# Other yield weights in the HGRN part of a woven decoder layer

### Which function is being tuned?

```python
def _layer(x, ...):
    h = _rmsnorm(x, norm_mix_g)
    u = jnp.einsum('btd,dc->btc', h, w_in)          # columns [HGRN2 q,f,i,g | RWKV-7 ... | branch gates]
    ...
    o_a, s_a_new = _hgrn2_branch(u_a, lb, hgrn_norm_w, s_a)
    o_b, s_b_new = _rwkv7_branch(u_b, u_b_prev, s_b, ...)
    y_a = o_a.astype(x.dtype) @ w_a_out
    y_b = o_b.astype(x.dtype) @ w_b_out
    x = x + (sigmoid(u_g[..., :D_MODEL]) * y_a + sigmoid(u_g[..., D_MODEL:]) * y_b) @ w_out
    h2 = _rmsnorm(x, norm_mlp_g)
    x = x + jnp.square(jax.nn.relu(h2 @ w_up)) @ w_down
    return x, ...

def _hgrn2_branch(u_a, lb, hgrn_norm_w, s0):
    q, fz, i, g = jnp.split(uf, 4, axis=-1)
    logf = jnp.log(lbh + (1.0 - lbh) * jax.nn.sigmoid(fz))
    k = (1.0 - lbh) * jax.nn.sigmoid(-fz)
    q = jax.nn.silu(q)
    o, S = _gla_chunked(q, k, i, logf, s0)           # chunks of 64, state 128x128, 4 heads
    o = o * lax.rsqrt(mean(o * o) + HGRN_NORM_EPS) * hgrn_norm_w * jax.nn.silu(g)
    return o, S
```

### Which lines change?

Only weights of yields change, in the same way in the three generators of the HGRN part (PE, ACT, DVE): 1.5 becomes 1.0 in the 12 projection steps, 1.2 becomes 1.9 in the 5 value steps, and 1.0 becomes 1.2 in the 23 yields of the transposes, the chunk steps, the mean square and the output norm. No instruction is added or removed.

```diff
@@ pe_hgrn
                 m.then_inc(*inc(("f_mm", "q_mm", "g_mm")[p], b, j))
-                yield 1.5
+                yield 1.0
...
                     m.then_inc(*inc("v_mm", b, j))
-                yield 1.2
+                yield 1.9
...
                 m.then_inc(*inc("kt_tr", b, i))
                 if i % 2:
-                    yield
+                    yield 1.2
...
                         m.then_inc(*inc("su_mm", 8 * b + 2 * i + ci))
-                yield
+                yield 1.2
...
                         if ci == 0:
                             m.then_inc(*inc("po_half", b, i))
-                            yield
+                            yield 1.2
                     m.then_inc(*inc("po_mm", b, i))
-                    yield
+                    yield 1.2
...
             m.then_inc(*inc("ms_mm", b))
-            yield
+            yield 1.2
...
                 e.matmul(pst[K.rb[i % 2]][:, 0:4 * r], spread8(i), B.rs8[0:8, 0:4 * r], start=True, stop=True).then_inc(*inc("rb_mm", b, i))
-                yield
+                yield 1.2
```

### Where does the old version spend its time?

One profiled execution on the slowest core, in us unless ns is written; L12 is line 12 of the kernel. 1 busy time (PEld: TensorE's weight loads), 2 busy tenths in 40 slices (PEclk: granted clock), 3 DMA queues, 4 the chain that ended last, 5 costly groups with the idle time before them and its releaser, 6 DMA issues.

```text
span 1803.3 us, 33348 instructions; the slowest of 8 cores (1790.6 to 1803.3 us)
## 1 busy us (share of the span) xinstructions
PE 1461.6 (81%) x13248; PEld 739.6 (41%) x13424; DVE 843.9 (47%) x1517; ACT 725.9 (40%) x1340; POOL 47.6 (3%) x92
## 2 busy tenths in 40 slices
PE   3667577788979788889889789879797888898994
PEld 2322466643433344424433345334343454344442
DVE  2456752534275734343457444352657344443232
ACT  3635555124366323343556234333664243324021
POOL 1000000000000000010000000000000000100000
PEclk9767555568989899989979899979898999898997
DMA  9965711145983457553413132344211131442231
GB/s 196 188 189 133 178 48 19 25 123 134 200 214 117 124 134 165 153 184 111 149 47 119 47 118 72 117 144 165 77 71 59 61 118 60 160 147 94 94 140 53
DMA packets 60837, 214.15 MB, mean 119 GB/s; under 512 B 20624, under 2 KB 29200, under 8 KB 44176
## 3 DMA queue, kind: packets, MB, share of 16 engines
q1 hardware_dynamic: 44384, 126.19, 20.6%
q0 software_dynamic: 12272, 58.56, 16.0%
q10 hardware_dynamic: 4032, 27.26, 4.4%
HBM read 198.13 MB, written 48.44 MB: 137 GB/s over the span
## 4 chain that ended last, share of the span: by engine, by line
PE 64%; DVE 16%; ACT 9%; issue 7%; DMA 2%; DVEq 0%; SPq 0%; ACTq 0%; POOL 0%; POOLq 0%
PE ps L1205 13%; PE ps L1189 11%; PE ps L1155 9%; PE ps L735 5%; PE ps L849 4%; PE ps L1167 3%; PE ps L946 2%; PE ps L1077 1%; PE ps L827 1%; PE ps L818 1%; PE ps L934 1%; PE ps L922 1%; DMA sb_xring<-wbfx 1%; PE ps L1023 1%; PE ps L1012 1%
## 5 line engine op out<-in xcount | busy, mean ns | idle before, releaser
L1189 PE MATMUL ps<-sb_hT,sb_yring 128*128 128x512 bf16 x972 | 253.2, 403 | 8.1 <-issue 5.9
L1205 PE MATMUL ps<-sb_yring,sb_ary 128*128 128x512 bf16 x964 | 229.9, 383 | 14.2 <-issue 7.7
L1868 DVE TENSOR_TENSOR sb_ary<-sb_ary 128x512 bf16<-128x512 f32 x128 | 87.9, 689 | 140.9 <-ACT sb_ary L1530 140.9
L1530 ACT ACTIVATE sb_ary<-ps 128x512 f32<-128x512 f32 x128 | 76.1, 597 | 186.6 <-PE ps L1189 186.3
L1189 PEld LDWEIGHTS ps<-sb_hT,sb_yring 128*128 128x128 bf16 x1024 | 95.9, 102 | 123.8 <-issue 37.4
L1205 PEld LDWEIGHTS ps<-sb_yring,sb_ary 128*128 128x128 bf16 x1024 | 93.7, 98 | 116.0 <-issue 17.1
L1155 PE MATMUL ps<-sb_hT,sb_yring 128*128 128x512 bf16 x499 | 127.3, 397 | 6.9 <-DVE sb_oT L1772 4.0
L1842 DVE SCALAR_TENSOR_TENSOR sb_ary<-sb_ary,ps 128x512 f32<-128x512 f32 x64 | 44.0, 688 | 186.8 <-PE ps L1155 184.9
L1879 DVE TENSOR_TENSOR sb_ary<-sb_ary,ps 128x512 f32<-128x512 f32 x64 | 44.0, 688 | 138.8 <-PE ps L1205 138.8
L1737 DVE TENSOR_TENSOR sb_arx<-ps,sb_arx 128x512 bf16<-128x512 f32 x80 | 55.1, 688 | 91.2 <-PE ps L946 90.8
L1407 ACT CAST sb_arx<-ps 128x512 bf16<-128x512 f32 x80 | 46.7, 584 | 123.7 <-PE ps L934 123.5
(11 more groups left out here) (414 smaller groups left out, 2464.6 us busy)
## 6 DMA issues: line engine op xcount, KB each, us to landing
sb_yring<-wbf SPq DMA_DIRECT2D x54, 1024.0 KB, 4.9
sb_xring<-wbfx ACTq DMA_DIRECT2D x24, 1024.0 KB, 5.9
sb_yring<-wy POOLq DMA_DIRECT2D x18, 1024.0 KB, 11.8
wbf<-sb_yring SPq DMA_DIRECT2D x18, 1024.0 KB, 6.5
sb_yring<-wbf SPq DMA_DIRECT2D x24, 768.0 KB, 4.9
sb_ary<-xp POOLq DMA_DIRECT2D x16, 512.0 KB, 6.3
y_p<-sb_ary POOLq DMA_DIRECT2D x16, 512.0 KB, 3.6
sb_yring<-wy POOLq DMA_DIRECT2D x8, 768.0 KB, 9.6
```

The source lines that it names most:

```text
L1189: m = e.matmul(p, wu[:, k, (fb % 4) * 128:(fb % 4 + 1) * 128], h[:, k, 0:n], start=k == 0, stop=k == 7)
L1205: m = e.matmul(p, M.aT[:, k, i * 128:i * 128 + r], wd[k // 8][:, k % 8, :], start=k == 0, stop=k == 15)
L1530: e.activation(M.rl[s % 2][:, 0:n], pst[next(bank)][:, 0:n], AF.Relu)._wait_ge(*on("up_mm", b, s)).then_inc(*inc("rl", b, s))
L1868: e.tensor_tensor(M.aT[:, s % 16, 0:n], rl, rl, ALU.mult)._wait_ge(*on("rl", b, s)).then_inc(*inc("aT", b, s))
```

### What were the times without the change?

| | before |
|---|---|
| time, median of 3 | 1810.79 us (1804.37 to 1811.32) |
| profiled execution | 1804.87 us; its slowest core's span 1803.3 us |
| PE busy | 81% of the span |
| DVE, ACT busy | 47%, 40% |
| chain that ended last | PE 64%, DVE 16%, ACT 9%, issue 7%, DMA 2% |
| mean granted TensorE clock, slowest core | 0.857 |

### What was expected?

PE's work was taken to bound the projections, ScalarE's table loads the value steps. A period gains 12.4 + 3.5 - 10.4 - 1.7 - 1.0 = 2.8 us, three make 8.4, plus 3 to 5 in the first: 1822 us, range 1803 to 1837.

### What happened to the run time?

Change in run time: +2.1%.

| | before | after |
|---|---|---|
| time, median | 1811.05 us | 1848.6 us |
| ratio of the times | | 1.021, 95% interval 1.0182 to 1.0239 |
| profiled execution, span of its slowest core | 1803.3 us (core 0) | 1845.6 us (core 6) |
| PE busy | 1461.6 us | 1466.5 us |
| ACT busy | 725.9 us | 748.6 us |

A forecast was written before the change was run, and what follows sets the result against it.

The forecast's parts named there:

- the part taken early: End of the HGRN part: it ends with one dense part more, which the RWKV projections then lack, 1.73 us given back.
- Projections shorten by 10.4 us a period: Projections: bounded by PE's work, they carry 7 merge parts and not 11, so 4 x 2.59 = 10.4 us less a period.
- Value steps grow by 12.4 us: Value steps: seven table loads, six more (7.7 us), and 2.4 us of Tanh on ScalarE; about 29.8 us from 17.4.
- Two output parts more behind them cost 3.5 us: Behind the value steps: two more output parts add 3.5 us a period.
- the output norm's wait gives 1.0 back: Output norm: a transpose part fills the wait for it, about -1 us a period.
- 3 to 5 us more for a weight piece in the first period: First period: PE already waits 2.0 us for a weight piece; shorter stages ahead add an estimated 3 to 5 us.
- The other side: Value steps: loads hide, PE's 20.7 us bounds (+3.3), a period loses 6 us, 1793 us; faster by over 0.5%: 0.15.

### Why was the prediction wrong?

The forecast was 1822 us with a range up to 1837; measured were 1848.6 us. The direction was right and the size, 11 us, not a third of the loss.

The main cause, which the forecast lacks: the new weights of the HGRN part add up to 44.3 and not 43.0, so every dense part behind it is taken 0.77 of a part earlier, against RWKV projections, scan and post whose own weights nobody touched. The forecast saw the part taken early and let the matter end in the RWKV projections. With the last weight of the HGRN part lowered by 1.3, so that only this shift was taken back, the changed kernel took 1817.4 us instead of 1848.6: 31.2 us. With the shift alone added to the kernel before, it took 1844.6 us against 1810.0. The lengthening that was expected from the change itself is the remaining 7.4 us.

Point by point:

- *Projections shorten by 10.4 us a period, since four merge parts of 2.59 us leave them.* Right: 10.0 us.
- *Value steps grow by 12.4 us, as Tanh and Ln take turns and cost six table loads.* Right, within 1 us: 13.2 us, with seven loads of 1.28 us in place of one. With Exp for Tanh in the four merge parts, which needs no load, they took 23.6 instead of 30.6 us and the kernel 1829.9 us. Each load is read from the timeline as 1.28 us with the next ACTIVATE 0.01 us behind it. The Trainium skill (ScalarE: Activation LUTs, "What ACT_TABLE_LOAD costs") puts a switch at 1283 ns for the load plus some 1380 ns of drain. The trace agrees on the first and shows no second part here, in the value steps of the second period: Identity (L1288) ends at 881.59 us, the load starts at 881.61 and the Tanh behind it at 882.90. The Trainium skill (ScalarE: Activation LUTs, "Table sets: the hidden batching unit") has the rule to batch activation calls by set; the change breaks it, with 18 loads more in the trace (a core's ScalarE busy for 748.6 us instead of 725.9).
- *Two output parts more behind them cost 3.5 us, the output norm's wait gives 1.0 back.* The chunk steps took 2.2 us and the output norm 1.6 us more, together 3.8, against 2.5 forecast. With the shift taken back the two came to 0.6 us, so the dense part that is pulled into the end of the output norm costs 3.2 us: it stands where the granted clock is at its lower level (0.50 from 943.5 to 950.3 us on core 6), and seven of its matmuls take 3.19 us there instead of 1.67.
- *The part taken early is given back by the RWKV projections, 1.7 us.* This is the step that failed, together with its silence on the rest of the period. The RWKV projections are 1.3 us shorter, but they hold 12 dense parts before and after; it is merely that everything has moved up by one, down to the end of the period. There the order against ScalarE and VectorE decides. Tile 3 of the scan and the last chain (the state updates behind it) grew by 5.2 us a period. Two dense parts stand ahead of post instead of one (1.73 us), and TensorE is at the lower of its two clock levels for 6.3 us instead of 0.3 (an estimate of 3 us). One cause of that is shown: the dense half's Square, which waits for PE and DVE, came to stand ahead of an eviction that PE needs (one wait of 2.03 us in place of two of 0.63). Issued one part later, that Square gave 2.3 us a period back in this stage, with 3.9 us at the lower level, and the kernel took 1835.6 us. Post grew by 1.7 us a period. The dense half's four last norm operations (4.87 us on DVE) come one step sooner, ahead of an operation that PE waits for (4.1 us, where it waited 2.6 us for ACT), and its Squares stand ahead of post's own (L1436), for which PE waits 12.0 us in all instead of 3.8; this is read from the timelines, no run took the norm operations away.
- *3 to 5 us more for a weight piece in the first period.* Too much: PE's wait for the value steps' weight piece, averaged over the eight cores, went from 0.8 to 2.8 us, and some cores had waited for an earlier piece instead: all such waits of that period went from 2.0 to 2.8 us.
- *The other side: the loads hide, the value steps take PE's 20.7 us and a period loses 6 us of time.* They did not hide. But with loads and shift both removed the kernel took 1797.4 us, 12.6 us below before. PE's work in the value steps is 20.8 us on core 6 with the loads gone, but the stage takes 23.6, as PE still idles for 2.4 us; a period, as the traces show it, is 3.2 us shorter and not 6.

The forecast of 1822 us lies near the 1817.4 us of the kernel without the shift: its account of the value steps and projections holds, and what it left out is the shift.

By stage, the shift of the changed kernel (against the one with the shift taken back) is 3.2 us a period in the output norm, -1.3 in the RWKV projections, 1.6 in tiles 0 to 2, 5.0 in tile 3 and last chain, and 1.7 in post: 10.3 us, three times that being the 31 us. Two thirds lie at the end of the period. Put in only ahead of the last chain, the same shift cost the kernel before 13.6 us. What remains open is why the clock falls in one stretch and not in another, and the 1.6 us in tiles 0 to 2.

### What carries over to other kernels?

When work is woven in by a running credit, a change of local weights also moves everything after it: keep the sum of the weights as it was, and count where each part lands up to the end of the period, on every engine. Look at what a part brings on the in-order helper engines: an operation there that waits for the part's own matmuls must not stand ahead of something that the critical engine needs next. Price a part by the clock of the stretch that it lands in. And a part whose activation function needs another table belongs in a stretch that uses that table already.

### What did the runs show of the hardware?

The clock cost more than the waits let expect. Behind a PE gap of 2.03 us seven matmuls took 2.71 us instead of 1.67, with the granted clock at 0.50 for 3.4 us, and behind 5.24 us sixteen took 6.06 us instead of 3.62. With the 2.03 us gap cut to 0.6 us the granted clock of that stage rose from 0.94 to 1.00 in the period looked at, and the stage was 4.4 us shorter on that core (PE's busy time 1.7 us of it) for a wait that was 1.4 us shorter; over all cores and periods it was 2.3 us shorter. A gap's length alone does not tell whether the clock falls: a gap of 1.84 us ahead of the same matmuls (L940) was followed by 3.4 us at 0.50 in the changed kernel and by none in the kernel with the later Square.

A switch of ScalarE between Tanh and Ln took 1.28 us of load and 0.03 us around it.
